# Other places in the queue for expert weights: late prefetches in front of the routing, and down matrices ahead of gate and up in the loop

**Profile.** One profiled execution on the slowest core, in us unless ns is written; L12 is line 12 of the kernel. 1 busy time (PEld: TensorE's weight loads), 2 busy tenths in 40 slices (PEclk: granted clock), 3 DMA queues, 4 the chain that ended last, 5 costly groups with the idle time before them and its releaser, 6 DMA issues. The chain is left out here.

```text
span 1396.7 us, 15794 instructions
## 1 busy us (share of the span) xinstructions
PE 1164.0 (83%) x6078; PEld 675.7 (48%) x6078; DVE 527.1 (38%) x962; ACT 264.2 (19%) x485; POOL 126.3 (9%) x204
## 2 busy tenths in 40 slices
PE   6999997959988777189999887799999499888870
PEld 5776663533433333068888744355545333333320
DVE  2799983143322221410110234266611523222215
ACT  3111125210000000210110133166612100000002
POOL 1400010001111110000000100022300011111110
PEclk9999998978999999679999999789999799999995
DMA  7414007049999995532514169550061499999935
GB/s 214 83 31 164 17 1 321 22 157 395 419 420 421 421 420 214 196 121 86 186 61 154 65 229 322 173 174 0 0 285 66 180 418 420 420 421 420 420 152 215
DMA packets 97953, 310.89 MB, mean 223 GB/s; under 512 B 22194, under 2 KB 52658, under 8 KB 73288
## 3 DMA queue, kind: packets, MB, share of 16 engines
q1 hardware_dynamic: 87366, 287.41, 53.6%
q0 software_dynamic: 9216, 17.85, 3.4%
q10 hardware_dynamic: 1298, 4.62, 0.9%
HBM read 295.56 MB, written 29.02 MB: 232 GB/s over the span
## 5 line engine op out<-in xcount | busy, mean ns | idle before, releaser
L1866 PE MATMUL psum<-arena 128*64 128x512 f32 x1024 | 229.6, 601 | 3.3 <-DVE arena L2127 3.3
L1880 PE MATMUL psum<-arena 128*64 128x512 f32 x512 | 144.3, 715 | 64.7 <-DMA arena<-moe_w_down 60.8
L1866 PEld LDWEIGHTS psum<-arena 128*64 128x64 f32 x1024 | 81.2, 139 | 145.9 <-issue 141.8
L1444 PE MATMUL psum<-arena 128*128 128x272 f32 x512 | 121.0, 398 | 1.6 <-DVE arena L1654 1.0
L584 PE MATMUL psum<-arena 128*128 128x272 f32 x512 | 119.8, 397 | 1.0 <-PEq L384 1.0
L1706 DVE SCALAR_TENSOR_TENSOR arena<-arena,vec 128x512 f32<-128x512 f32 x169 | 113.3, 744 | 0.0
L1880 PEld LDWEIGHTS psum<-arena 128*64 128x64 f32 x512 | 44.9, 162 | 138.8 <-issue 133.3
L584 PEld LDWEIGHTS psum<-arena 128*128 128x128 f32 x512 | 98.5, 193 | 22.0 <-issue 1.4
L1444 PEld LDWEIGHTS psum<-arena 128*128 128x128 f32 x512 | 97.7, 192 | 23.6 <-issue 2.9
L2156 DVE TENSOR_TENSOR arena<-arena,psum 128x256 f32<-128x256 f32 x32 | 13.5, 421 | 216.9 <-ACT arena L2056 216.9
L2170 DVE COPY arena<-psum 128x512 f32<-128x512 f32 x32 | 22.1, 692 | 130.7 <-PE psum L1880 130.7
(11 more groups left out here) (268 smaller groups left out, 1324.5 us busy)
## 6 DMA issues: line engine op xcount, KB each, us to landing
arena<-moe_w_gate SPq DMA_DIRECT2D x64, 1024.0 KB, 22.5
arena<-moe_w_up SPq DMA_DIRECT2D x64, 1024.0 KB, 28.4
arena<-moe_w_down SPq DMA_DIRECT2D x64, 1024.0 KB, 27.3
arena<-cache_k SPq DMA_DIRECT2D x32, 512.0 KB, 4.8
arena<-cache_v SPq DMA_DIRECT2D x32, 512.0 KB, 5.0
arena<-sb_w_qkv SPq DMA_DIRECT2D x12, 1024.0 KB, 6.2
arena<-conv_w_pw SPq DMA_DIRECT2D x16, 512.0 KB, 5.5
arena<-rows_out SPq DMA_DIRECT2D x16, 512.0 KB, 6.4
```

What stands on the lines that cost most here:

```text
L1444: last = mm(K.ps[2 * h + n][:, 0:HALF], K.c_w[ct % 3][:, k, h, :], HT[:, k, n * HALF:(n + 1) * HALF], start=(k == 0), stop=(k == KT - 1))
L1866: last = mm(out[half[q], :].rearrange("t (m f) -> t m f", m=2), xe[:, k, half[q]], w[:, :, k, :], start=(k == 0), stop=(k == KT - 1))
L1880: last = mm(K.ps[4 + n][half[q], :], hT[:, j, half[q]], w[:, j, n * 512:(n + 1) * 512], start=(j == 0), stop=(j == NJ - 1))
```

**Timings so far.**

| | us |
|---|---|
| time, median of 3 runs | 1400.18 |
| the profiled execution's span | 1396.7 |
| PE busy | 1164.0 (83%) |
| gate and up products (L1866), busy | 229.6 |
| down products (L1880), busy; idle before them | 144.3; 64.7, of it 60.8 for `moe_w_down` |
| HBM read, written | 295.56 MB, 29.02 MB |

**Computes.**

```python
def hier_moe(x, w_coarse, b_coarse, w_fine, b_fine, w_gate, w_up, w_down):
    # coarse top-1 of 4 groups, then top-2 of the 8 experts in that group -> comb (tokens x 32)
    ...
    h = jax.nn.silu(jnp.einsum('nd,edf->nef', xt, w_gate)) * jnp.einsum('nd,edf->nef', xt, w_up)
    y = jnp.einsum('nef,efd->nd', h * comb[:, :, None], w_down)
    return y.reshape(B, T, D_MODEL)
...
for i in range(DEPTH):                       # DEPTH = 2
    ...
    yp = yp + mp                             # the mixer's output product, added
    yp = yp + hier_moe(rmsnorm(yp, norm_ffn[i]), *mw)
```

**Change tried.**

`late` drops its wait for the normalised rows and asks for all five downs and for one gate and up; the second gate and up follows in it after the router products. `rest`, and with it the wait for the first gathered rows, is gone. In the loop the two downs that a pair has freed are asked for first, after that pair's down product, and the gate and up of the same step behind them.

```diff
-    def late(self, sp, free, router):
-
-        sp.wait_ge(router.s["hn"], NB)
+    def late(self, sp, free, held, router):
+
         self.down(sp, 0)
         self.down(sp, 1)
         self.into(sp, free)
-        sp.wait_ge(router.s["sums"], NB)
-
-    def rest(self, sp, held):
-
         for e in range(2, RDN):
             self.down(sp, e)
+        sp.wait_ge(router.s["sums"], NB)
         self.into(sp, held)
...
             sp.wait_ge(s["y"], 8)
             sp.wait_ge(s["ys"], 1)
-            K.feed[1].late(sp, 6, rows)
+            K.feed[1].late(sp, 6, 5, rows)
...
-            K.feed[0].late(sp, 5, router)
+            K.feed[0].late(sp, 5, 6, router)
...
-            sp.wait_ge(s_gather, 16)
-            feed.rest(sp, 6 - layer)
             for n in range(1, PAIRS):
+                for e in (2 * n + RDN - 2, 2 * n + RDN - 1):
+                    if e < NE:
+                        sp.wait_ge(s["y"], n)
+                        feed.down(sp, e)
                 for e in (2 * n + RIN - 2, 2 * n + RIN - 1):
                     if e < NE:
                         sp.wait_ge(s["gu"], n)
                         feed.into(sp, e)
-                for e in (2 * n + RDN - 2, 2 * n + RDN - 1):
-                    if e < NE:
-                        sp.wait_ge(s["y"], n)
-                        feed.down(sp, e)
```

**Predicted.** The weight stream at 420 GB/s was taken to bound the expert loop. Per layer, a 4.4 us later start plus 1.5 us for the gather less 3.6 us of tail gave about +2.3 us, +4.6 in all: 1405 us, range 1398 to 1411.

**Effect.** The kernel now needs 0.9% more time.

The changed kernel takes 1412.45 us (median of 5 runs, 1406.48 to 1414.54), the kernel before 1400.13 us beside it: a ratio of 1.009 with a 95% interval of 1.0065 to 1.0115. It is slower, by about 12 us. Measured once more in a later session it took 1408.31 us against 1399.85 us, ratio 1.0076 (1.0049 to 1.0103), 8.5 us slower. The profiled execution of the changed kernel is the fastest of its five runs (1406.48 us): its span is 8.0 us longer than that of before, less than the medians differ.

The account below looks back on a forecast made before the run.

Parts of the forecast that it names:

- The weight stream is the limit: Expert loop: DMA engines full at 420 GB/s over 1270 to 1320 us, TensorE busy for 41.28 of 50 us.
- the prediction's estimate of 12.5 us for the matrices behind it: End of the layer before the change: five matrices still to come after TensorE's last wait for a down matrix, 12.5 us.
- The first request of the loop would come 5.7 us later: Loop start, layer 1: the next weight request waits for the first down product, so the loop's stream starts 5.7 us later.
- The gathers of token rows that fit into the gap: Empty queue before the loop's first request: gathers run there, making the 5.7 us later start about 4.4 us net.
- The first gather would be 1.5 us late: Ahead of the expert loop: the first gather shares the engines with the last prefetched matrices, about 1.5 us more.
- The tail behind the stream would be 3.6 us shorter: End of the layer: gate and up come last, leaving 12.5 us of work instead of 16.1 us, 3.6 us saved.
- The sum: Both layers' experts: late start, late gather and shorter tail together give about +2.3 us a layer, +4.6 us in all.

**Why the prediction was wrong: the right mechanism, with the first gather sized at a quarter.**

**The main cause.** The change loses 12.3 us (1400.13 to 1412.45 us) because the nine prefetched weight matrices are still running when the first gather of token rows is issued. The gather is issued at the same time as before (1108.7 against 1108.8 us in layer 1) and takes 10.0 us to land instead of 3.7. In layer 0 it takes 8.8 instead of 3.8. The first gate and up product starts 5.9 us later in layer 1 (4.2 in layer 0), and as the loop's next weight request waits behind it, the weight stream, which sets the end, starts later by as much. The wait for the first down product, which the change put ahead of that request, adds to it; the shorter work behind the stream takes some back. With only the last four of the nine matrices held back until the first gather had landed, the kernel took 1400.51 us, a ratio of 1.000 (0.9978 to 1.0021) to the kernel before: the loss was gone. With the early prefetch alone and the loop in its old order, 1406.17 us against 1399.85 were measured, 1.0051 (1.0028 to 1.0075).

The gather and the weights ran at the same time: over 1110 to 1117 us the DMA engines were 97% busy at 399 GB/s, and the gather was in at 1118.7 us, when the weights had run out. The Trainium skill says, in "DMA: Bandwidth & Descriptors", "Queues, rings and completion order", that each DMA engine goes round the queue rows it has work for and serves a whole packet of one before it turns to the next. The trace agrees that the gather shares the engines with the weights (10.0 against 3.7 us); how the turns were dealt no run here shows.

**The weight stream is the limit.** Right. In the middle of the loop the DMA engines move 416 to 423 GB/s before and after, in windows of 20 us, and from the loop's first request to the landing of the last gate and up matrix layer 1 takes 1353.87 - 1137.40 = 216.5 us after. From the first request of before (1125.48) to the end of its last wait for a down matrix (1329.96), with the prediction's estimate of 12.5 us for the matrices behind it, it is 217.0 us. By the windows of before the stream does end there, but the estimate is right by luck: at 300 GB/s some 3.8 MB came in over those 12.5 us, where five matrices at 420 GB/s would be 5.2 MB:

```profile
1329.96:1342.50 12.54, 12.02 (x60) 5.35 (x62) 1.67 (x4) 0.98 (x2) 1.01 (x1) 1.00 0.74 300
1342.50:1346.00 3.50, 3.50 (x18) 1.22 (x20) 1.07 (x2) 0.00 (x0) 0.00 (x0) 1.00 0.07 30
```

**The first request of the loop would come 5.7 us later, at the end of the first down product instead of the first gate and up product.** Right in size: the two ends lie 1137.36 - 1131.73 = 5.6 us apart after. It costs less than that at the end. With downs first in every step of the old kernel's loop, the two layers' experts, each from the last router product to the last down product, took 6.5 us more than with downs first in all steps but the first (3.9 us by the median times, 1398.67 against 1394.79). In the second of these kernels the first request came 5.6 us earlier in each layer, but the stream slackened ahead of the second step's requests, and up to the last gate and up product it took 218.9 instead of 216.5 us in layer 1 (220.3 instead of 218.0 in layer 0).

**The gathers of token rows that fit into the gap ahead of the first request would give back 1.3 us.** Hardly: the stream was 0.5 us shorter, as the two lengths above show.

**The first gather would be 1.5 us late.** This is the step that failed: the term was sized at about a quarter. In layer 1 the gather took 6.3 us longer to land and the first product started 5.9 us late; in layer 0 it was 5.0 and 4.2 us. The prediction had the nine matrices in by about 1113 us, so that the gather would share the engines for a few microseconds only; they ran until about 1117 us, and the gather landed 1.7 us behind them. A row that would have sized it better stood in the trace of before, in the list of all its DMA issues (count, then median us from issue to landing):

```profile
arena<-rows_in,arena POOLq DMA_INDIRECT x32, 8.5
```

There the median gather, with the weight stream running beside it, takes 8.5 us to land, against 3.7 us for the first one of layer 1 in its gap.

**The tail behind the stream would be 3.6 us shorter.** Right in layer 1, and somewhat short in layer 0: the work behind the stream's end went from 16.1 us (28.6 us from its last wait for a down matrix to the end of the last product, less the estimated 12.5 us of transfers) to 12.7 us (1353.87 to 1366.56), in layer 0 by the same reckoning from 18.4 to 14.1 us. It is the gain of the change, and it can be had alone: with downs first in all steps but the first, and nothing else changed, the kernel took 1394.79 us, a ratio of 0.9973 (0.9958 to 0.9989) to the kernel before.

**The sum.** From the last router product to the last down product layer 1 took 8.2 us longer and layer 0 5.3 us, 13.5 us in all, where the prediction had 2.3 us a layer, 4.6 in all. In layer 1 the loop's first request came 12.1 us later, counted from the start of that router product (45.6 us behind it instead of 33.5), the stream behind it was 0.5 us shorter and the work behind the stream 3.4 us shorter. In layer 0 the three were 9.4 us later, 0.2 us longer and 4.3 us shorter. The prediction had 7.2 us for the first of them (5.7 for the wait for the down product and 1.5 for the gather); what it lacked there, 4.9 and 2.2 us, is the gather's to within half a microsecond (5.9 and 4.2 us, less 1.5).

Put together from kernels that differ in one of the edits, by the same stretches: the order of the later steps -3.3 us, the order of the first step +6.5 us, the early prefetch +10.3 us. These are one profiled execution per kernel, and the terms are not exactly additive: with the early prefetch in place the first step's order is worth 2.9 to 4.4 us. The median times do not split the loss in the same way. By them the early prefetch costs 6.3 us with the old order (1399.85 to 1406.17), 6.6 us with the old order in the first step alone (1394.79 to 1401.40), and 13.8 us with the new order throughout (1398.67 to 1412.45; 9.6 us with the 1408.31 us of the later session). So the late gather costs in every order; whether it costs more when the first request also waits for the first down product, and where the difference between traces and times comes from, stays open.

The direction was right. The time of 1412.45 us lies 1.5 us above the range of 1398 to 1411, and the 1408.31 us of the later session lie inside it, by luck: there too the first gather took 8.8 us to land in both layers, about 5 us more than before, where the prediction had 1.5.

**What to carry to other kernels.**

Before a prefetch is moved forward, look for small transfers on the critical path in the time that it will now fill, and take their price from rows in which they run beside the stream, not from rows in a gap. Bulk loads that nobody needs yet go behind such a transfer: asking for the last 4 MiB of the prefetch only after the gather made the changed kernel 12 us faster (1412.45 to 1400.51 us). And in a queue with a fixed order, the first request after a prefetch decides when the stream starts; give it the earliest event that allows it, and change the order only from the second step on (1394.79 us here, against 1400.04 of the kernel before).

**What the runs showed of the hardware that was not expected.**

A gate and up product is longer after a long wait. In both profiled executions of the changed kernel, the first product of each stage aside, those that had waited for weights for up to 1.44 us took 7.09 us, and those that had waited for 4.18 us and more took 8.78 to 10.04 us. In between the wait alone does not tell: after 2.79 us one took 7.09 us, after 2.24 us in the other execution one took 8.78 us. Two of layer 1, from the timeline of the changed kernel:

```profile
1204.55 9.38 PE L1862 MATMUL psum<-arena 128*64 128x512 f32 x32 [4.77 <-DMA arena<-moe_w_up]
...
1220.63 7.09 PE L1862 MATMUL psum<-arena 128*64 128x512 f32 x32 [1.10 <-DMA arena<-moe_w_up]
```

The granted clock falls with it, to a mean of 0.86 over 1270 to 1320 us, between the levels of 1.2 and 2.4 GHz. In the middle of the loop this should cost nothing, since the DMA engines stay full there (421 GB/s over the same stretch); at the end of the stream it does. The last gate and up product of layer 0 came after a wait of 3.21 us and took 8.50 us, and the work behind the stream is 14.1 us there, against 12.7 us in layer 1, where the last one took 7.09 us.
